# Six of the eight weight chunks of the last gate, and the gate's input, split into high and low parts

## The chip, the cores and the metric

The kernel runs on all 8 cores of one Trainium2 chip. Each core computes 128 of the 1024 rows of the sequence and needs no data from the others. The metric is the device time in microseconds (us) of the slowest core.

## The reference, cut to what matters

Two encoder layers work on x of 1024 x 1024. The first mixes tokens by retention, the second by sliding-window attention. Each then applies a squared-ReLU MLP, a layer norm, and adds an embedding that a sigmoid gate scales. The change lies in the last two lines of the second layer:

```
for i in range(DEPTH):
    h = retention_mixer(...) if i == 0 else swa_sink_mixer(...)
    x = layer_norm(alpha * x + h, ln_mix_g[i], ln_mix_b[i])
    x = layer_norm(alpha * x + sq_relu_mlp(x, mlp_w1[i], mlp_w2[i]), ln_ffn_g[i], ln_ffn_b[i])
    gate = jax.nn.sigmoid(x @ ple_w_gate[i])
    x = x + gate * (p[i] @ ple_w_proj[i])
```

## The kernel before, in words

**Chunks.** All weights come from memory in chunks of 128 partitions x 1024 numbers (512 KB), in the order of a list, CHUNKS. SyncE issues one transfer for each (line 623), into a slot of a ring of raw buffers, as soon as the chunk that held the slot is used. The last chunks of the list are the 32 of the second MLP's output weight (`down1`), two of `ple_w1` and eight of the last gate (`gate1`, numbered 0 to 7). Gate chunks 0 to 3 hold the columns 0 to 511 of `ple_w_gate`, 256 of its rows each; chunks 4 to 7 hold the columns 512 to 1023.

**Two ways of a product.** A chunk is either *split* or *direct* (function `direct`, line 92). Of a split chunk ScalarE writes a copy rounded to the type fp32r, the high part (line 1283), and VectorE the difference of raw and high, the low part (line 1654). The low part lets the raw slot go and lets TensorE begin. The other operand is split in the same way, and TensorE makes three fp32r products: high by high, high by low, low by high (lines 812, 815 and 818 in `w_form`). A direct chunk is multiplied raw, in fp32, by an operand that isn't split (line 827 in `w_direct`). TensorE does each such fp32 product in two passes, so the trace has two MATMUL records of it.

The high and low parts lie in a ring of six pairs of buffers at the end of the kernel. ScalarE may overwrite a pair once TensorE has begun the chunk behind the one that held it (semaphore `w_used`). ScalarE and VectorE each go through a fixed program in order: where their function `split(upto)` stands in it, they split every chunk up to that number.

**The end of the kernel.** TensorE ends `down1` with the left half of the columns first, then the right half. It multiplies `ple_w1` (two direct chunks). VectorE makes the layer norm in `token_norm`: the sum and its statistics of the left half (lines 2144 and 2148), then of the right half, the mean and variance (line 2152); ScalarE takes the root (line 1576); VectorE writes four normed quarters of 256 columns (lines 2158 and 2165). TensorE transposes each quarter (`x3_turn`, line 839), ScalarE copies it out of PSUM into `x3t` (line 1582). Then follows the gate, all of it direct: gate chunks 0 to 3 into one bank (line 827), with the transposes of the last two quarters between them; then all four chunks 4 to 7 for the columns 512 to 895 (line 1242, products of 384 columns), and once more for the last 128 columns (line 1242). ScalarE applies the sigmoid to each of these three parts (`GATES`, line 1630), VectorE multiplies and adds (lines 2245 and 2246), SyncE writes the part out (line 632).

Of the kernel before, what the change touches and what calls it, by code (L numbers as in the profile page):

```python
# [22 lines left out]
F32 = mybir.dt.float32  # L23
F32R = mybir.dt.float32r
ACT = mybir.ActivationFunctionType
ALU = mybir.AluOpType
# [3 lines left out]
P = 128  # L30
# [43 lines left out]
MASK_MORE = 4  # L74
PROBS = 3
FIRST_O, OPEN_O, FIRST = 4, 3, 4
RAW_FIRST, RAW_OUT, RAW_LATE = 8, 3, 3
TOK = WIN // 2
LAST_DOWN = (0, 2, 1, 3)
# [12 lines left out]
def direct(chunk):  # L92

    if chunk[0] == "w_o":
        return chunk[1] < 2 * FIRST_O
    return chunk[0] in ("ple_w0", "gate0", "ple_w1", "swa_kv", "swa_o", "gate1") or (chunk[0] == "up0" and chunk[1] < FIRST)


EARLY = 6
# [234 lines left out]
def build(nc, given, out):  # L334
    ctx = ExitStack()
    with ctx:
# [89 lines left out]
        qw = wide("qw", 9 * D, [P, GROUPS, 2 * OWN])  # L426
        xt1 = wide("xt1", 8 * D, [P, KT, 2, OWN], F32R)
        x3t = wide("x3t", 8 * D, [P, KT, OWN])
        prob = wide("prob", 10 * D, [P, PROBS, 4, KEYS])
        hsq = wide("hsq", 10 * D, [P, 2, HALF])  # L430
        pt = wide("pt", 8 * D, [P, 2, 4 * KEYS])
# [40 lines left out]
        def sem(name):  # L472
            return ctx.enter_context(nc.semaphore(name))
# [33 lines left out]
            sem(n) for n in ("max_done", "exp_done", "scale_done", "pt_done", "ot_done"))  # L507
        acc_set, mv_done, sd_done, x_normed, xt_hi, xt_lo = (
            sem(n) for n in ("acc_set", "mv_done", "sd_done", "x_normed", "xt_hi", "xt_lo"))
        hsq_done, ht_hi, ht_lo, gate_done, out_done, pp_done = (  # L510
            sem(n) for n in ("hsq_done", "ht_hi", "ht_lo", "gate_done", "out_done", "pp_done"))

# [204 lines left out]
        def _(pe):  # L717
# [105 lines left out]
            def w_direct(b, left, end, begin=False, between=None):  # L823

                w = direct_chunk()
                for a in range(2):
                    mm = pe.matmul(ps[:, b, :], left(a), w[:, a * HALF:(a + 1) * HALF], start=begin and a == 0,  # L827
                                   stop=end and a == 1)
                    if a == 0:
                        release(mm)  # L830
                        if between:
                            between()
                owed[0] += 1
                return mm
# [349 lines left out]
            def turn_x(name, first, c):  # L1184
                pe.wait_ge(x_normed, first + c + 1)
                turn((name, c), [acc[:, c * Q + j * P:c * Q + (j + 1) * P] for j in range(Q // P)])
# [40 lines left out]
                ple1(c)  # L1227
            turned_ahead("x3_turn", QUARTERS)
            b = bank(("gate1", 0))
            for c in range(QUARTERS):  # L1230
                pe.wait_ge(xt_hi, QUARTERS + c + 1)
                mm = w_direct(b, lambda a: x3t[:, 2 * c + a, :], c == QUARTERS - 1, c == 0)
                if c < 2:
                    turn_x("x3_turn", QUARTERS, 2 + c)
            mm.then_inc(bank_full[b], 1)

            slots = [direct_chunk() for c in range(KT // 2)]
            for i, part in enumerate(GATES[1:]):
                b, n = bank(("gate1", 1 + i)), part.stop - part.start
                for k in range(KT):  # L1240
                    at_ = k % 2 * HALF + part.start - HALF
                    mm = pe.matmul(ps[:, b, 0:n], x3t[:, k, :], slots[k // 2][:, at_:at_ + n], start=k == 0, stop=k == KT - 1)
                    if k < KT - 1:
                        release(mm)
                mm.then_inc(bank_full[b], 1)
            assert next(order, None) is None and started[0] == len(WEIGHTS) and taken[0] == len(DIRECT_STREAM)


# [1 line left out]
        def _(act):  # L1250
# [341 lines left out]
            for j in range(UPS + 1):  # L1592
# [25 lines left out]
                    split(NTH["down1", 4 * j - 1])  # L1618
                elif 0 < j < UPS:
                    split(AHEAD[NTH["down1", 4 * j - 1]])  # L1620
            split(len(WEIGHTS) - 1)
            root(1)
            ple1(0)
            turned("x3_turn", range(2))
            ple1(1)
            turned("x3_turn", range(2, QUARTERS))
            warm(ACT.Sigmoid)
            for c, h in enumerate(GATES):
                b = full(act, ("gate1", c))
# [4 lines left out]
        def _(dv):  # L1634
# [500 lines left out]
            def token_norm(n, jobs, name):  # L2135
# [4 lines left out]
                for c, job in enumerate(jobs):  # L2140
                    h = slice(c * HALF, (c + 1) * HALF)
                    x = ps[:, full(dv, job), :]
                    if n > 0:
                        chain(dv.scalar_tensor_tensor(out=acc[:, h], in0=acc[:, h], scalar=ALPHA, in1=x,
                                                      op0=ALU.mult, op1=ALU.add))
                        dv.sem_inc(free(job), 1)
                        x = acc[:, h]
                    st = dv.bn_stats(stats[:, c, :], x)
                    if n == c == 0:
                        split(first_up + 3)  # L2150
                chain(st)
                dv.bn_aggr(mv[:], stats[:].rearrange("p a b -> p (a b)")).then_inc(mv_done, 1)
                dv.wait_ge(mv_done, n + 1)
# [52 lines left out]
            for j in range(UPS + 1):  # L2206
# [29 lines left out]
                if j == UPS - 1:  # L2236

                    split(NTH["down1", 4 * j - 1])
                elif 0 < j < UPS:
                    split(AHEAD[NTH["down1", 4 * j - 1]])  # L2240
            split(len(WEIGHTS) - 1)
            token_norm(1, [("down1", c) for c in range(2)], "x3_turn")
            for c, h in enumerate(GATES):
                dv.wait_ge(gate_done, c + 1)
                chain(dv.tensor_tensor(gate1[:, h], gate1[:, h], pp1[:, h], ALU.mult))
# [107 lines left out]
```

## Time and profile before

| | us |
|---|---|
| runs without profile, three | 656.02, 656.03, 733.55 (median 656.03) |
| the profiled execution's own time | 656.28 |
| its span on the slowest core (core 6), first to last instruction | 654.5 |
| spans of the eight cores | 652.9 to 654.5 |

The profiled execution took 656.28 us, 1.8 us more than its span: what lies around the span is not in the trace. Times in the trace count from the start of the span. In a timeline each row has the start, the duration, the engine, the line of the program, what is written and read, and in brackets the idle time before it and who ended it. PE is TensorE, DVE VectorE, ACT ScalarE, SPq the queue on which SyncE issues transfers. The durations of PE records overlap, since matmuls are pipelined: what one costs in a row of them is the distance from its start to the start of the next.

### The profile page before, as it was taken

To read this page: it belongs to the slowest core of one execution; us is meant where nothing else is said; L and a number is where in the kernel's file an instruction comes from. 1 tells how busy PE (TensorE), PEld (TensorE's weight loads), DVE (VectorE), ACT (ScalarE), POOL (GpSimd) and SP (SyncE) were. 2 spreads that over 40 slices of the span, in tenths; PEclk is the share of its full clock that TensorE was granted. 3 is DMA by queue.
4 is the path that set the end of the run, shared out by engine and by line. 5 is a ranking of instruction groups with operands and counts; after the bars stand their busy time and mean duration, and the time that the engine had idled before them with its cause. 6 is when DMAs were issued, how large, how long until landed. Compare 5 with 4: busy or idle time off the path is not lost.

```text
span 654.5 us, 10085 instructions; the slowest of 8 cores (652.9 to 654.5 us)
## 1 busy us (share of the span) xinstructions
PE 648.8 (99%) x3792; PEld 587.9 (90%) x3792; DVE 459.8 (70%) x702; ACT 333.6 (51%) x535; POOL 60.8 (9%) x76
## 2 busy tenths in 40 slices
PE   9999999999999999999999999999999999999998
PEld 7888888999999999999999999999998657888864
DVE  4584452877628886787788887666287768999882
ACT  4432221466525544445377665555156567687742
POOL 0068461600000000000200000000000000000000
PEclk9999999999999999999999999999999999999999
DMA  8957426478721934799698576877298989999970
GB/s 258 309 164 230 101 96 112 124 204 228 230 83 55 287 128 129 219 285 263 157 303 279 181 234 197 259 227 227 79 295 263 326 296 308 335 329 322 335 258 32
DMA packets 40496, 143.19 MB, mean 219 GB/s; under 512 B 4800, under 2 KB 5616, under 8 KB 40448
## 3 DMA queue, kind: packets, MB, share of 16 engines
q1 hardware_dynamic: 38160, 135.55, 66.6%
q0 software_dynamic: 2288, 7.00, 4.6%
q8 instruction: 30, 0.49, 0.3%
q14 instruction: 18, 0.15, 0.1%
HBM read 141.22 MB, written 1.31 MB: 218 GB/s over the span
## 4 chain that ended last, share of the span: by engine, by line
PE 98%; DVE 1%; ACT 0%; issue 0%; DVEq 0%; ACTq 0%
PE ps L795 26%; PE ps L799 12%; PE ps L770 9%; PE ps L812 5%; PE ps L818 5%; PE ps L815 5%; PE ps L960 3%; PE ps L964 3%; PE ps L963 3%; PE ps L827 3%; PE ps L941 3%; PE ps L912 3%; PE ps L917 3%; PE ps L916 3%; PE ps L899 1%; PE ps L895 1%
## 5 line engine op out<-in xcount | busy, mean ns | idle before, releaser
L1283 ACT ACTIVATE wh<-raw 128x1024 fp32r<-128x1024 f32 x108 | 113.2, 1054 | 91.8 <-PE ps L795 59.5
L1654 DVE TENSOR_TENSOR wl<-raw,wh 128x1024 fp32r<-128x1024 f32 x108 | 134.5, 1257 | 28.9 <-ACT wh L1283 28.2
L795 PE MATMUL ps<-xw,wh 128*128 128x384 f32 x384 | 111.0, 361 | 0.0
L799 PE MATMUL ps<-xw,wl 128*128 128x192 f32 x384 | 96.4, 251 | 0.0
L799 PEld LDWEIGHTS ps<-xw,wl 128*128 128x128 f32 x384 | 73.3, 191 | 0.2
L795 PEld LDWEIGHTS ps<-xw,wh 128*128 128x128 f32 x384 | 72.1, 188 | 0.2
L795 PE MATMUL ps<-h,wh 128*128 128x384 f32 x208 | 60.1, 361 | 0.0
L799 PE MATMUL ps<-h,wl 128*128 128x192 f32 x208 | 52.5, 252 | 0.0
L799 PEld LDWEIGHTS ps<-h,wl 128*128 128x128 f32 x208 | 39.7, 191 | 0.0
L795 PEld LDWEIGHTS ps<-h,wh 128*128 128x128 f32 x208 | 39.0, 188 | 0.0
L912 PE MATMUL ps<-xs,wh 128*128 128x512 f32 x80 | 31.8, 397 | 0.0
L917 PE MATMUL ps<-xs,wl 128*128 128x512 f32 x80 | 31.6, 394 | 0.0
L916 PE MATMUL ps<-xs,wh 128*128 128x512 f32 x80 | 31.6, 394 | 0.0
L1297 ACT ACTIVATE lo_half<-ps 128x192 f32<-128x192 f32 x40 | 13.1, 327 | 23.6 <-PE ps L799 23.6
L960 PE MATMUL ps<-dec,wh 128*128 128x384 f32 x72 | 24.1, 335 | 0.0
L1654 DVE TENSOR_TENSOR wl_spin<-raw,wh_spin 128x1024 fp32r<-128x1024 f32 x17 | 20.8, 1221 | 4.7 <-ACT wh_spin L1283 4.7
L964 PE MATMUL ps<-dec,wl 128*128 128x384 f32 x72 | 23.8, 331 | 0.0
L963 PE MATMUL ps<-dec,wh 128*128 128x384 f32 x72 | 23.8, 330 | 0.0
L1333 ACT ACTIVATE us<-ps 128x384 fp32r<-128x384 f32 x16 | 7.8, 485 | 30.1 <-PE ps L964 30.1
L812 PE MATMUL ps<-wh,xt 128*128 128x512 f32 x54 | 22.2, 410 | 0.8 <-ACT xt L1582 0.6
L1755 DVE TENSOR_TENSOR us<-ps,us 128x384 fp32r<-128x384 f32 x16 | 8.9, 555 | 19.7 <-ACT us L1333 19.7
L1701 DVE TENSOR_TENSOR rot<-ps,sinb 128x512 f32<-128x512 f32 x8 | 5.5, 686 | 23.7 <-PE ps L917 23.2
(376 smaller groups left out, 1625.0 us busy)
## 6 DMA issues: line engine op xcount, KB each, us to landing
raw<-in_down SPq DMA_DIRECT2D x40, 512.0 KB, 5.4
raw<-in_up SPq DMA_DIRECT2D x31, 512.0 KB, 6.5
raw<-in_w_g SPq DMA_DIRECT2D x16, 512.0 KB, 4.4
raw<-in_x_tok SPq DMA_DIRECT2D x16, 512.0 KB, 5.7
raw<-in_w_v SPq DMA_DIRECT2D x16, 512.0 KB, 4.2
raw<-in_w_q SPq DMA_DIRECT2D x8, 512.0 KB, 9.9
raw_late<-in_up SPq DMA_DIRECT2D x8, 512.0 KB, 9.0
raw<-in_w_o SPq DMA_DIRECT2D x7, 512.0 KB, 10.5
```

The lines of the kernel that those rows point to most:

```text
L770: mm = pe.matmul(ps[:, b, 0:columns], w[:, k % KT * P:(k % KT + 1) * P], right(k), start=k == 0, stop=end)
L795: first = pe.matmul(ps[:, b, 0:2 * WIN], wh[s][:, w], x, start=k == 0, stop=False)
L799: mm = pe.matmul(ps[:, b, WIN:2 * WIN], wl[s][:, w], x[:, 0], start=False, stop=k == chunks * KT - 1)
L812: first = pe.matmul(ps[:, b, :], xh_, w_hi, start=begin and c == a == 0, stop=False)
L912: first = pe.matmul(ps[:, b, :], wh[s][:, w], xs[:, 0, k, cut], start=k == 0, stop=False)
L916: pe.matmul(ps[:, b, :], wh[s][:, w], xs[:, 1, k, cut], start=False, stop=False)
L917: mm = pe.matmul(ps[:, b, :], wl[s][:, w], xs[:, 0, k, cut], start=False, stop=k == KT - 1)
L960: first = pe.matmul(to, wh[s][:, w], hi, start=j == 0, stop=False)
L963: pe.matmul(to, wh[s][:, w], lo, start=False, stop=False)
L964: mm = pe.matmul(to, wl[s][:, w], hi, start=False, stop=j == JT - 1)
L1283: act.activation(wh[slot][:], raw[r][:], ACT.Copy).then_inc(raw_hi, 1)
L1654: dv.tensor_tensor(lo, src, hi.bitcast(F32), ALU.subtract).then_inc(raw_lo, 1)
```

## The change

The set of direct chunks loses the gate chunks 2 to 7 (`GATE_RAW` is 2), so these are split like others. A new buffer `x3s` holds the high and low part of the gate's input; ScalarE writes the high part from `x3t` (`gate_input_hi`), VectorE the low part (`gate_input_lo`). TensorE does the columns 0 to 511 with chunks 0 and 1 raw, then chunks 2 and 3 by three products each; both last transposes come behind gate chunk 0. The columns 512 to 895 are done by three products of 384 columns with the split chunks 4 to 7. The last 128 columns stay as they were, from the raw slots of chunks 4 to 7. The splits stand at new places in the programs of ScalarE and VectorE. The order in which chunks come from memory, their slots and the slots of all earlier chunks are the same as before.

```diff
+GATE_RAW = 2
@@ def direct(chunk)
-    return chunk[0] in ("ple_w0", "gate0", "ple_w1", "swa_kv", "swa_o", "gate1") or (chunk[0] == "up0" and chunk[1] < FIRST)
+    if chunk[0] == "gate1":
+        return chunk[1] < GATE_RAW
+    return chunk[0] in ("ple_w0", "gate0", "ple_w1", "swa_kv", "swa_o") or (chunk[0] == "up0" and chunk[1] < FIRST)
@@ buffers
+        x3s = wide("x3s", 0, [P, KT, 2, OWN], F32R)
@@ tensor
             b = bank(("gate1", 0))
+            for c in range(GATE_RAW):
+                pe.wait_ge(xt_hi, QUARTERS + c + 1)
+                w_direct(b, lambda a: x3t[:, 2 * c + a, :], False, c == 0)
+                if c == 0:
+                    for q in range(GATE_RAW, QUARTERS):
+                        turn_x("x3_turn", QUARTERS, q)
+            for c in range(GATE_RAW, QUARTERS):
+                pe.wait_ge(x3_lo, c - GATE_RAW + 1)
+                mm = w_form(b, 1, lambda a: own(x3s, 2 * c + a), begin=False, end=c == QUARTERS - 1)
+            mm.then_inc(bank_full[b], 1)
+
+            pe.wait_ge(x3_lo, QUARTERS - GATE_RAW + 1)
+            b, h = bank(("gate1", 1)), slice(GATES[1].start - HALF, GATES[1].stop - HALF)
             for c in range(QUARTERS):
-                pe.wait_ge(xt_hi, QUARTERS + c + 1)
-                mm = w_direct(b, lambda a: x3t[:, 2 * c + a, :], c == QUARTERS - 1, c == 0)
-                if c < 2:
-                    turn_x("x3_turn", QUARTERS, 2 + c)
+                s = chunk()
+                for a in range(2):
+                    x_hi_, x_lo_ = own(x3s, 2 * c + a)
+                    w_hi, w_lo = (w[s][:, a * HALF + h.start:a * HALF + h.stop] for w in (wh, wl))
+                    to, last = ps[:, b, 0:h.stop - h.start], c == QUARTERS - 1 and a == 1
+                    first = pe.matmul(to, x_hi_, w_hi, start=c == a == 0, stop=False)
+                    if a == 0:
+                        first.then_inc(w_used, 1)
+                    pe.matmul(to, x_hi_, w_lo, start=False, stop=False)
+                    mm = pe.matmul(to, x_lo_, w_hi, start=False, stop=last)
             mm.then_inc(bank_full[b], 1)
...
+            b, n = bank(("gate1", 2)), D - GATES[2].start
+            for k in range(KT):
+                w = raw[RAW_PLACE[CHUNKS.index(("gate1", QUARTERS + k // 2))][0]]
+                at_ = k % 2 * HALF + HALF - n
+                mm = pe.matmul(ps[:, b, 0:n], x3t[:, k, :], w[:, at_:at_ + n], start=k == 0, stop=k == KT - 1)
+            mm.then_inc(bank_full[b], 1)
@@ scalar
-            split(len(WEIGHTS) - 1)
+            def gate_input_hi(first, parts):
+                t = slice(Q // P * first, Q // P * (first + parts))
+                act.activation(x3s[:, t, 0, :], x3t[:, t, :], ACT.Copy).then_inc(x3_hi, 1)
+            split(NTH["down1", 4 * UPS - 1])
+            split(NTH["gate1", GATE_RAW + 2])
             root(1)
             ple1(0)
+            split(NTH["gate1", GATE_RAW + 3])
             turned("x3_turn", range(2))
             ple1(1)
-            turned("x3_turn", range(2, QUARTERS))
+            split(NTH["gate1", GATE_RAW + 4])
+            for c in range(GATE_RAW, QUARTERS):
+                turned("x3_turn", [c])
+                gate_input_hi(c, 1)
+            gate_input_hi(0, GATE_RAW)
+            split(len(WEIGHTS) - 1)
             warm(ACT.Sigmoid)
@@ vector, token_norm, behind the left half's bn_stats
+                    elif n == 1 and c == 0:
+                        split(NTH["gate1", GATE_RAW])
@@ vector, the end
+            def gate_input_lo(first, parts, nth):
+                t = slice(Q // P * first, Q // P * (first + parts))
+                dv.wait_ge(x3_hi, nth)
+                dv.tensor_tensor(x3s[:, t, 1, :], x3t[:, t, :], x3s[:, t, 0, :].bitcast(F32), ALU.subtract).then_inc(x3_lo, 1)
+            split(NTH["down1", 4 * UPS - 1])
+            token_norm(1, [("down1", c) for c in range(2)], "x3_turn")
+            split(NTH["gate1", GATE_RAW + 1])
+            gate_input_lo(GATE_RAW, 1, 1)
+            split(NTH["gate1", GATE_RAW + 2])
+            gate_input_lo(GATE_RAW + 1, 1, 2)
+            gate_input_lo(0, GATE_RAW, 3)
             split(len(WEIGHTS) - 1)
-            token_norm(1, [("down1", c) for c in range(2)], "x3_turn")
```

How instructions move. On TensorE, from the first gate product on, this stood before (raw_59 and raw_55 hold the gate chunks 0 and 1, raw_ot chunk 2, raw_window_65 chunk 3, raw_window_66 chunk 4, and so on; line 839 is a transpose):

```order
L827 MATMUL ps<-raw_59,x3t 128x512 x2
L839 MATMUL ps<-idt,acc 128x128 x2
L827 MATMUL ps<-raw_55,x3t 128x512 x2
L839 MATMUL ps<-idt,acc 128x128 x2
L827 MATMUL ps<-raw_ot,x3t 128x512 x2
L827 MATMUL ps<-raw_window_65,x3t 128x512 x2
L1242 MATMUL ps<-raw_window_66,x3t 128x384 x2
```

On TensorE this stands there after (lines 832 and 844 are the former 827 and 839; wh_73 and wl_74 hold the high and low part of gate chunk 2):

```order
L832 MATMUL ps<-raw_59,x3t 128x512 x2
L844 MATMUL ps<-idt,acc 128x128 x4
L832 MATMUL ps<-raw_55,x3t 128x512 x2
L817 MATMUL ps<-wh_73,x3s 128x512
L820 MATMUL ps<-wl_74,x3s 128x512
L823 MATMUL ps<-wh_73,x3s 128x512
```

The fourth quarter's transpose moved ahead of gate chunk 1, and behind that chunk the products of two parts begin. Each raw product of chunk 2 has become three; twelve stand for chunks 2 and 3. At the end of TensorE's program, where the products of 384 columns give over to the last 128 columns, this stands after (wh_113 is chunk 7):

```order
L1254 MATMUL ps<-wh_113,x3s 128x384
L1257 MATMUL ps<-wl_114,x3s 128x384
L1258 MATMUL ps<-wh_113,x3s 128x384
L1265 MATMUL ps<-raw_window_66,x3t 128x128 x2
L1265 MATMUL ps<-raw_window_67,x3t 128x128 x2
```

Twenty-four products of 384 columns stand where eight raw ones stood; the last eight products, of 128 columns, are unmoved.

On VectorE, from the statistics of the left half on, after (line 1687 is the low part of a chunk, the former 1654; rows with line 2193 and 2200 are the norm's, as before):

```order
L2181 BN_STATS stats<-acc 128x6
L1687 TENSOR_TENSOR wl_74<-raw_ot,wh_73 128x1024
L2177 SCALAR_TENSOR_TENSOR acc<-acc,ps 128x512
```

and, behind the norm's last quarter, where before only the three parts' last products and sums followed:

```order
L2200 SCALAR_TENSOR_TENSOR acc<-acc,rstd,ln_148 128x256
L1687 TENSOR_TENSOR wl_53<-raw_window_65,wh_50 128x1024
L2280 TENSOR_TENSOR x3s<-x3t,x3s 128x2x128
L1687 TENSOR_TENSOR wl_54<-raw_window_66,wh_51 128x1024
L2280 TENSOR_TENSOR x3s<-x3t,x3s 128x2x128
L2280 TENSOR_TENSOR x3s<-x3t,x3s 128x4x128
L1687 TENSOR_TENSOR wl_52<-raw_window_67,wh_49 128x1024
L1687 TENSOR_TENSOR wl_spin<-raw_queries,wh_spin 128x1024
L1687 TENSOR_TENSOR wl_114<-raw_heads,wh_113 128x1024
```

One low part moved in between the two halves' statistics, and five of them with three pieces of the input's low part stand behind the norm.

On ScalarE, from the last split of `down1` to the last sigmoid's table, after (line 1304 is the high part, 1597 the root, 1603 the copy into x3t, 1645 the input's high part):

```order
L1304 ACTIVATE wh_51<-raw_window_66 128x1024
L1597 ACTIVATE sd<-mv,eps 128x1
L1441 ACTIVATE pp_141<-ps 128x512
L1304 ACTIVATE wh_49<-raw_window_67 128x1024
L1603 ACTIVATE x3t<-ps 128x256 x2
L1441 ACTIVATE pp_141<-ps 128x512
L1304 ACTIVATE wh_spin<-raw_queries 128x1024
L1603 ACTIVATE x3t<-ps 128x256
L1645 ACTIVATE x3s<-x3t 128x2x128
L1603 ACTIVATE x3t<-ps 128x256
L1645 ACTIVATE x3s<-x3t 128x2x128
L1645 ACTIVATE x3s<-x3t 128x4x128
```

The high parts of gate chunks 2, 3 and 4 now stand ahead of the root (the last of them is the first row), chunk 5 between the root's successor and the first transposed quarter, chunk 6 ahead of the third quarter, and chunk 7 behind the last row shown.

## Rows read from the trace of the kernel before

**Rows 1.** The page: span, TensorE's busy time, the clock slices and the chain's shares.

```profile
span 654.5 us, 10085 instructions; the slowest of 8 cores (652.9 to 654.5 us)
...
PE 648.8 (99%) x3792; PEld 587.9 (90%) x3792; DVE 459.8 (70%) x702; ACT 333.6 (51%) x535; POOL 60.8 (9%) x76
...
PEclk9999999999999999999999999999999999999999
...
PE 98%; DVE 1%; ACT 0%; issue 0%; DVEq 0%; ACTq 0%
```

**Rows 2.** Timeline of TensorE, the gate: start, duration, engine, line, operation.

```profile
637.03 1.95 PE L827 MATMUL ps<-raw,x3t 128*128 128x512 f32 x4
...
642.70 1.88 PE L827 MATMUL ps<-raw_window,x3t 128*128 128x512 f32 x4
644.41 2.74 PE L1242 MATMUL ps<-raw_window,x3t 128*128 128x384 f32 x8
...
649.57 1.05 PE L1242 MATMUL ps<-raw_window,x3t 128*128 128x128 f32 x8
```

**Rows 3.** Timeline of TensorE, split products of 512 columns, behind a transpose and in steady work.

```profile
594.74 0.47 PE L812 MATMUL ps<-wh_spin,xt 128*128 128x512 f32 x1
595.05 0.39 PE L815 MATMUL ps<-wl_spin,xt 128*128 128x512 f32 x1
...
600.36 0.40 PE L812 MATMUL ps<-wh,h 128*128 128x512 f32 x1
...
602.93 0.39 PE L818 MATMUL ps<-wh,h 128*128 128x512 f32 x1
```

**Rows 4.** Timeline of TensorE, split products of 384 columns in the retention stage.

```profile
239.68 0.34 PE L963 MATMUL ps<-dec,w_window 128*128 128x384 f32 x1
...
240.38 0.34 PE L964 MATMUL ps<-dec,w_window 128*128 128x384 f32 x1
```

**Rows 5.** Timeline of ScalarE from the last split of `down1` to the first sigmoid.

```profile
627.46 1.05 ACT L1283 ACTIVATE wh<-raw_residual 128x1024 fp32r<-128x1024 f32 x1
634.70 0.29 ACT L1576 ACTIVATE sd<-mv,eps 128x1 f32<-128x1 f32 x1 [6.18 <-DVE mv L2152]
634.90 0.58 ACT L1420 ACTIVATE pp<-ps 128x512 f32<-128x512 f32 x1
636.54 0.38 ACT L1582 ACTIVATE x3t<-ps 128x256 f32<-128x256 f32 x1 [1.07 <-PE ps L839]
...
639.24 0.38 ACT L1582 ACTIVATE x3t<-ps 128x256 f32<-128x256 f32 x1 [0.90 <-PE ps L839]
...
641.66 1.28 ACT L1259 ACT_TABLE_LOAD   x1
...
644.61 0.60 ACT L1630 ACTIVATE gate<-ps 128x512 f32<-128x512 f32 x1 [1.45 <-PE ps L827]
```

**Rows 6.** Timeline of VectorE from the last split of `down1` to the last sum.

```profile
629.12 1.22 DVE L1654 TENSOR_TENSOR wl<-raw_residual,wh 128x1024 fp32r<-128x1024 f32 x1
630.25 0.68 DVE L2144 SCALAR_TENSOR_TENSOR acc<-acc,ps 128x512 f32<-128x512 f32 x1
631.08 0.69 DVE L2148 BATCH_NORM_STATS2 stats<-acc 128x6 f32<-128x512 f32 x1
632.89 0.69 DVE L2144 SCALAR_TENSOR_TENSOR acc<-acc,ps 128x512 f32<-128x512 f32 x1 [1.12 <-PE ps L818]
...
638.05 0.48 DVE L2165 SCALAR_TENSOR_TENSOR acc<-acc,rstd,ln 128x256 f32<-128x256 f32 x1
645.24 0.69 DVE L2245 TENSOR_TENSOR gate<-gate,pp 128x512 f32<-128x512 f32 x1 [6.70 <-ACT gate L1630]
...
652.19 0.29 DVE L2246 TENSOR_TENSOR acc<-acc,gate 128x128 f32<-128x128 f32 x1
```

**Rows 7.** Transfers of gate chunks 3 to 5: issues in SyncE's timeline, then to landing.

```profile
612.78 3.71 SPq L623 DMA_DIRECT2D raw_window<-in_gate  x3
...
raw_window<-in_gate SPq DMA_DIRECT2D x3, 512.0 KB, 17.2
```

More of the change, by code:

```diff
@@ L509, in build @@
             sem(n) for n in ("acc_set", "mv_done", "sd_done", "x_normed", "xt_hi", "xt_lo"))
+        x3_hi, x3_lo = sem("x3_hi"), sem("x3_lo")
         hsq_done, ht_hi, ht_lo, gate_done, out_done, pp_done = (
@@ L1229, in _ @@
             b = bank(("gate1", 0))
-            for c in range(QUARTERS):
-                pe.wait_ge(xt_hi, QUARTERS + c + 1)
-                mm = w_direct(b, lambda a: x3t[:, 2 * c + a, :], c == QUARTERS - 1, c == 0)
-                if c < 2:
-                    turn_x("x3_turn", QUARTERS, 2 + c)
-            mm.then_inc(bank_full[b], 1)
[L1237 to L1245, printed above, removed]
+            for c in range(GATE_RAW):
[4 more added lines that the diff above has]
+                        turn_x("x3_turn", QUARTERS, q)
```

## The prediction

> **What bounds the kernel now.** I read the page first. TensorE is busy for 648.8 of 654.5 us, its granted clock is in the top tenth in all 40 slices, and the chain that ended last is 98% TensorE [rows 1]. So time is won only by taking work or a wait off TensorE, or off the short tail behind it. Then I read the three timelines of the last 25 us, because the change touches nothing earlier: the slots, the transfers and the splits up to the last `down1` chunk are the same.
>
> TensorE's timeline shows a gate without a gap [rows 2]. A raw chunk against 512 columns takes 1.71 us (642.70 to 644.41, four records, 0.43 us each). The products of 384 columns take 5.16 us (644.41 to 649.57, 16 records, 0.32 us each). ScalarE has nothing between its last split at 627.46 and the root at 634.70: it waits 6.18 us for the variance [rows 5]. VectorE is idle 1.12 us between the two halves' statistics, for TensorE, and 6.70 us between the norm's end and the first gate part [rows 6]. These are the holes into which the splits go.
>
> **What TensorE no longer does.** Gate chunks 2 and 3 raw: 2 x 1.71 = 3.42 us. Chunks 4 to 7 raw on 384 columns: 5.16 us. Together 8.58 us [rows 2].
>
> **What it does instead.** Split products of 512 columns begin 2.57 us apart over 11 steps (600.36 to 602.93), so 0.234 us each [rows 3]. Twelve of them are 2.80 us. Behind fp32 work the first takes 0.31 us until the next begins (594.74 to 595.05) instead of 0.234 [rows 3]; I add 0.08 us once. Products of 384 columns are shown by the retention stage: four steps in 0.70 us (239.68 to 240.38), 0.175 us each [rows 4]; 24 of them are 4.20 us. Together 7.08 us. TensorE's own gain is 8.58 - 7.08 = **1.50 us**: 0.54 on the first part, 0.96 on the second. The last 128 columns and both `ple_w1` chunks are unchanged. The retention stage gives two products in a row the same moving operand kind and other weights, as here, but its streams are other buffers; the bounds for the 24 products are half the spacing of the raw records here, 24 x 0.161 = 3.87 us, and the spacing of 512 columns, 24 x 0.234 = 5.6 us. That is a gain between 0.1 and 1.8 us; I take the row with the same width.
>
> The Trainium skill has a formula for this spacing (TensorE: Matmul & The Clock Gate, section "Back-to-back issue gap"): an isolated product of N columns costs N/2.4 + 2.5 ns at the full clock, 216 ns for 512 and 162 ns for 384 columns. The trace doesn't agree: 234 and 175 ns, both 8% longer. By the formula the gain would be a rival, below.
>
> **Does each part arrive in time?** I walk the new programs with the old durations.
>
> Transfers: the chunks 3 to 5 are issued from 612.78 on, the last of the three within 3.71 us of it, and take 17.2 us to landing [rows 7]. So chunk 3 is there at 630.0 and chunk 5 by 633.7 at the latest; chunk 4 lies between, at about 632. ScalarE makes the high parts of 2, 3 and 4 in its idle stretch, the last by 633.0, 1.7 us ahead of the root at 634.70. Queued behind these waits are the root, the copy of `ple_w1`, and all copies of x; so this is the one place where a late transfer would cost the norm. Chunk 5 starts at 635.5, behind the copy at 634.90, and ends at 636.5; the first transposed quarter comes at 636.54 [rows 5]. It costs nothing, or 0.05 us. Chunk 6 fits ahead of 639.24 in the same way: the copy of the second `ple_w1` half ends some 0.9 us before that, so it could delay that quarter by 0.1 us, but quarter 2 is needed later than before (below).
>
> VectorE: the low part of chunk 2 takes 1.22 us [rows 6] and stands in a gap of 1.12 us. Two operations without a wait between them begin sooner than the first one's recorded end (629.12 to 630.25, 1.13 us apart where the record is 1.22 long [rows 6]), so I count 0; the bound is 0.10 us on the norm. From the norm's end at 638.53 on: the low part of chunk 3 until 639.7; then it waits for ScalarE's high part of quarter 2 of the input. That piece has no row: a copy of 256 columns from PSUM takes 0.38, of 1024 from the chip's memory 1.05 us [rows 5]; I take 0.40 and both ends for the range. ScalarE copies quarter 2 out at 639.24 to 639.62 and ends its high part at 640.1. VectorE's low part of 256 columns: the nearest row is 0.48 us for 256 columns [rows 6], upper bound 0.69, the length for 512. It ends at 640.6. TensorE wants it behind chunk 1, which is where chunk 3 began less one raw chunk: 642.70 - 1.71 = 640.99. Margin 0.4 us. Then the low parts of chunk 4 (until 641.8) and of quarter 3 (642.2); TensorE wants quarter 3 at 640.99 + 0.08 + 6 x 0.234 = 642.5. Margin 0.3 us. The low part of quarters 0 and 1 ends at 642.9, and TensorE wants it at 643.9. Behind it stand chunks 5, 6 and 7, done at 644.0, 645.2 and 646.3; TensorE wants them at 643.9 + 1.05 per chunk: 644.9, 646.0 and 647.0. VectorE needs 1.13 us for a chunk of which TensorE makes 1.05 us of work, so the margin shrinks from 0.9 to 0.7 us and never closes. ScalarE's high part of chunk 7 needs TensorE to have begun chunk 2 (640.99) and starts at 641.3; the sigmoid's table (1.28 us [rows 5]) is then loaded by 643.9, when the first part is full.
>
> **The tail.** TensorE is done 1.5 us earlier. VectorE's product for the first part, at 645.24 before, now waits for the last low part, 646.3: that part is written out 1 us later than before, but the second part needs VectorE only from about 648.7 on, so nothing waits. The last sum begins at 650.7 instead of 652.19 [rows 6], and the last transfer is the same.
>
> **Sum.** 656.28 - 1.50 = 654.8 us for the profiled execution. The median of the runs shown is 0.25 us lower, so I forecast 654.6 us. Its own range takes the gain of 0.1 to 1.8 us: 654.2 to 655.9.
>
> **Rivals.**
>
> *The cover is too thin.* The margins of 0.4 and 0.3 us are the smallest. If the input's pieces take 0.6 and 0.69 us, chunk 3's products wait about 0.5 us, and with a late low part of a chunk 0.7: 655.2 to 655.8. For it: three engines hand over in turn. Against it: the rows of both engines repeat to 0.01 us.
>
> *The products are not faster here.* If a product of two parts behind raw work stayed near 0.287 us for 512 columns (a third of a raw pair), nothing would change: 656.0. Against it: `down1` just ahead runs at 0.234.
>
> *Slower, by the root.* ScalarE now waits for the transfers of chunks 2 to 4 with the root behind them. A landing of chunk 4 later than 634.70 - 1.05 = 633.65 delays the norm, and TensorE with it, by the same time. From 635.15 on, 3.2 us later than in this trace, the kernel is slower than before; with a landing 5 us later than here it is 656.0 + 1.8 = 657.8 us. Against it: 17.2 us to landing in this trace, and TensorE was never seen to wait for these chunks.
>
> *The larger gain.* With 0.216 and 0.162 us per product the new work would be 12 x 0.216 + 24 x 0.162 = 6.48 us and the gain 2.1 us: 653.9 us. This is the formula of the Trainium skill named above. All rows of this trace speak against it.
>
> **How the numbers follow.** Forecast 0.76; cover too thin 0.10; no faster products 0.05; slower by the root 0.04; larger gain 0.05. The range takes in the rivals on both sides and the spread of undisturbed runs, 0.25 us: 653.8 to 656.2. About 2% (13 us) is what a measurement of this kernel can tell from no change, and no case comes near it: faster by more 0.01, within 0.98, slower by more 0.01.
>
> **What would show it.** In the changed profile: split products of 384 columns 0.175 us apart, the first part's bank full 0.5 us earlier against the norm's end, the root at the same distance from the variance, VectorE's low parts ending ahead of TensorE's use, no idle time of TensorE between 637 and its end. A wait of TensorE on lines 817 or 1254, or of the root behind a split, would show a step wrong; so would a gain that lies in another stage.

## The result, and the profile after

The changed kernel takes 654.16 us (median of 10 runs, 653.88 to 654.63), the kernel before 655.82 us (median of 8 runs, 655.29 to 656.23). Two more runs of before (733.55 and 753.95 us) and nearly all of the first eight experiments' had cores at a lower granted clock, whatever the kernel, so they are left out here, and a median near 675 us below compares only with before's of that kind (675.99 us for the first four experiments, 676.16 for the next four). The ratio is 0.9976, with a 95% interval of 0.9966 to 0.9985: a gain of 1.0 to 2.2 us, 0.24% in the middle. Forecast was 654.6 us. By the bound of 2% this is no change, as forecast, but the interval excludes 1.

The spans of the cores went from 652.9 to 654.5 us to 650.8 to 652.4 us. The page of the profiled execution:

```profile
span 652.4 us, 10132 instructions; the slowest of 8 cores (650.8 to 652.4 us)
...
PE 646.7 (99%) x3804; PEld 589.6 (90%) x3804; DVE 467.8 (72%) x711; ACT 340.8 (52%) x544; POOL 60.8 (9%) x76
...
PE 97%; DVE 2%; ACT 0%; issue 0%; DVEq 0%; ACTq 0%
```

Beside [rows 1], TensorE's products are busy 2.1 us less, its weight loads 1.7 us more, VectorE 8.0 and ScalarE 7.2 us more. TensorE's share of the chain went from 98% to 97%, VectorE's from 1% to 2%. The chain of waits at the end of the changed kernel, in order of time (start, duration, what):

```profile
631.27 1.12 DVE wl L1687
...
636.72 1.78 PE ps L832 x4
638.50 0.44 PE ps L844 x4
638.93 1.72 PE ps L832 x4
640.65 0.23 PE ps L817
...
643.22 0.23 PE ps L823
643.45 0.18 PE ps L1254
...
647.47 0.17 PE ps L1258
647.65 1.80 PE ps L1265 x16
649.45 0.02 issue
649.47 0.29 ACT gate L1663
...
649.78 0.30 DVE gate L2292
...
650.10 0.29 DVE acc L2293
```

Each new piece of work can be read off this chain. Chunks 2 and 3: twelve products from 640.65 to 643.45, 2.80 us. Columns 512 to 895: 24 products from 643.45 to 647.65, 4.20 us. The last 128 columns: 1.80 us. No piece between 636.72 and 649.45 belongs to another engine. The same chain of before shows 3.44 us for chunks 2 and 3 and 6.96 us for both last parts:

```profile
641.14 3.44 PE ps L827 x8
644.58 6.96 PE ps L1242 x32
```

VectorE's timeline after, from the gap between the statistics on [rows 6]:

```profile
630.58 0.69 DVE L2181 BATCH_NORM_STATS2 stats<-acc 128x6 f32<-128x512 f32 x1
631.19 1.21 DVE L1687 TENSOR_TENSOR wl<-raw_ot,wh 128x1024 fp32r<-128x1024 f32 x1
632.41 0.69 DVE L2177 SCALAR_TENSOR_TENSOR acc<-acc,ps 128x512 f32<-128x512 f32 x1
...
633.97 0.21 DVE L2187 BATCH_NORM_AGGREGATE mv<-stats 128x2 f32<-128x12 f32 x1
...
639.70 0.43 DVE L2280 TENSOR_TENSOR x3s<-x3t,x3s 128x256 fp32r<-128x256 f32 x1 [0.51 <-ACT x3s L1645]
640.04 1.22 DVE L1687 TENSOR_TENSOR wl<-raw_window,wh 128x1024 fp32r<-128x1024 f32 x1
641.18 1.02 DVE L2280 TENSOR_TENSOR x3s<-x3t,x3s 128x256 fp32r<-128x256 f32 x2
...
644.39 1.22 DVE L1687 TENSOR_TENSOR wl<-raw_heads,wh 128x1024 fp32r<-128x1024 f32 x1
```

The low part of chunk 2 fits into the gap, with nothing to spare: from the left half's statistics to the right half's sum it is 1.83 us (630.58 to 632.41), and it was 1.81 before [rows 6], but the chain now names this low part (its row at 631.27) where it named TensorE before. The low part of quarter 2 of the input (quarters count from 0) is ready at 640.13, TensorE uses it at 640.65; the last low part ends at 645.61, and chunk 7 is used at 646.61.

**The measure of the experiments.** The time of a run depends on the opening too, where the cores differ. So I read a stretch on every core: from the start of the variance (BATCH_NORM_AGGREGATE) to the start of VectorE's last sum of 128 columns. Before: 17.74 us on all eight cores (634.45 to 652.19 on the slowest). After: 16.13 to 16.15 us (633.97 to 650.10 on the slowest). The gain in it is 1.59 to 1.61 us on every core. In each experiment the eight cores of the profiled execution agree in it within 0.04 us, where nothing else is said.

### The profile page after: what moved, and what is told of

The parts are those of the page before. It is cut to its first block, busy times and chain, and to the rows that moved or that the text cites. A ratio compares the mean times of both kernels' runs of the same rounds, so it can differ in the third digit from the quotient of the medians.

```text
span 652.4 us, 10132 instructions; the slowest of 8 cores (650.8 to 652.4 us)
## 1 busy us (share of the span) xinstructions
PE 646.7 (99%) x3804; PEld 589.6 (90%) x3804; DVE 467.8 (72%) x711; ACT 340.8 (52%) x544; POOL 60.8 (9%) x76
## 4 chain that ended last, share of the span: by engine, by line
PE 97%; DVE 2%; ACT 0%; issue 0%; DVEq 0%; ACTq 0%
PE ps L800 26%; PE ps L804 12%; PE ps L775 9%; PE ps L817 5%; PE ps L823 5%; PE ps L820 5%; PE ps L965 3%; PE ps L969 3%; PE ps L968 3%; PE ps L946 3%; PE ps L917 3%; PE ps L921 3%; PE ps L922 3%; PE ps L832 3%; PE ps L900 2%; PE ps L904 1%
```

## The experiments

**The second part alone.** Gate chunks 2 and 3 raw, 4 to 7 split.

```diff
-        return chunk[1] < GATE_RAW
+        return chunk[1] < QUARTERS
...
-            for c in range(GATE_RAW):
+            for c in range(QUARTERS):
                 pe.wait_ge(xt_hi, QUARTERS + c + 1)
...
```

ScalarE and VectorE make the high and low parts of chunks 2 and 3 no more.

> Gate chunks 0 to 3 are raw as before the change, only chunks 4 to 7 are split and only the columns 512 to 895 are done by products of two parts. The measure is the stretch from the start of the variance (BATCH_NORM_AGGREGATE) to the start of VectorE's last sum on the slowest core: 17.74 us before, 16.13 us after the change. Theory (TensorE's own work in each part): the 384-column part gives 5.16 - 4.20 = 0.96 us, so the stretch is 16.78 us and the time about 655.0 us where before has 655.95. Rival (the saving needs both parts, or half of it lies outside the gate): a stretch above 17.2 us or under 16.4 us.

Stretch 16.80 to 16.81 us on all cores, median 675.12 us. The 384-column part gives 0.94 us.

**The first part alone.** Chunks 2 and 3 split, 4 to 7 raw with the code of before.

```diff
-        return chunk[1] < GATE_RAW
+        return not GATE_RAW <= chunk[1] < QUARTERS
...
```

> Only gate chunks 2 and 3 are split; chunks 4 to 7 are raw as before the change, for both the 384 and the 128 columns. Theory: the 512-column part gives 3.44 - 2.80 = 0.64 us, so the stretch from the variance to the last sum is 17.10 us (17.74 before, 16.13 after), time about 655.3 us. With the 0.08 us that I had added for the step from fp32 to fp32r work it would be 17.18 us. Rival (the two parts aren't additive): a sum of this gain and that of the run with the second part only that differs from 1.61 us by over 0.2 us.

Stretch 17.08 to 17.10 us, median 675.48 us: 0.65 us. The two parts add up to 1.59 of 1.61 us; within 0.02 us they are independent. The 0.08 us for the step from fp32 to fp32r isn't there: with it the stretch would have been 17.18 us.

**The low part of chunk 2 behind the norm.**

```diff
-                    elif n == 1 and c == 0:
-                        split(NTH["gate1", GATE_RAW])
```

> The changed kernel, but the low part of gate chunk 2 isn't made in VectorE's 1.1 us gap between the two halves' statistics; it stands behind the norm, ahead of that of chunk 3. Everything behind it on VectorE moves by 1.14 us. In the changed kernel's trace the input's low part of quarter 2 ends 0.5 us and that of quarter 3 0.45 us ahead of its use, chunk 7's low part 1.0 us ahead. Theory (cover thin but real): TensorE waits about 0.1 us at chunk 2 and again about 0.1 to 0.2 us at chunk 3, the 384-column part is fed in time; stretch 16.3 to 16.5 us (16.13 in the changed kernel). Rival 1 (VectorE is the bound as soon as the gap isn't used): a full 1.14 us, 17.3 us. Rival 2 (ample cover): 16.13 us, no wait.

Stretch 16.52 to 16.55 us, just above the expected range, median 674.67 us. The use of the gap is worth 0.40 us, not the 1.14 of the low part. TensorE's timeline of core 1 shows both places. From the start of raw chunk 1 to the second split product it is 2.27 us (637.68 to 639.95), in the changed kernel 1.95 (638.77 to 640.72): 0.32 us lost at chunk 2, where I had expected 0.1. From there to the second product of chunk 3 it is 1.48 us instead of 1.40: 0.08 us lost at chunk 3.

```profile
637.68 1.88 PE L832 MATMUL ps<-raw,x3t 128*128 128x512 f32 x4
...
639.95 0.39 PE L820 MATMUL ps<-wl,x3s 128*128 128x512 f32 x1
...
641.12 0.47 PE L817 MATMUL ps<-wh,x3s 128*128 128x512 f32 x1
641.43 0.39 PE L820 MATMUL ps<-wl,x3s 128*128 128x512 f32 x1
```

**The high parts of chunks 5 and 6 ahead of the root.**

```diff
-            split(NTH["gate1", GATE_RAW + 2])
+            split(NTH["gate1", GATE_RAW + 4])
             root(1)
```

> The changed kernel, but ScalarE makes the high parts of gate chunks 5 and 6 too ahead of the root, so the root waits for the landing of chunk 6. By the issue times and 17.4 us to landing chunk 6 is there about 0.1 us before the variance and its high part ends 0.8 us behind it. Theory (my rival slower by the root is a real mechanism, one us of lateness costs one us): the stretch from the variance to the last sum grows from 16.13 to about 16.9 us, the root waits in the trace for the high part, and half of the change's gain is gone. Rival (the norm's end isn't on the path, TensorE has slack there): the stretch stays within 0.1 us of 16.13.

The expectation failed on seven cores: 16.12 to 16.14 us, median 674.55 us. There chunk 6 landed sooner than I had worked out: on core 0 its transfer took 15.8 us, where I had reckoned with 17.4. On core 4 it took 17.2 us, and there the stretch is 16.51 us:

```profile
633.45 1.06 ACT L1304 ACTIVATE wh_spin<-raw_queries 128x1024 fp32r<-128x1024 f32 x1 [0.23 <-DMA raw_queries<-in_gate]
634.41 0.28 ACT L1597 ACTIVATE sd<-mv,eps 128x1 f32<-128x1 f32 x1
```

The root began 0.78 us behind the variance (633.63) instead of 0.24, 0.54 us late, and the stretch grew by 0.38: the price of a late root, on one core.

**The last 128 columns split too.**

```diff
-                mm = pe.matmul(ps[:, b, 0:n], x3t[:, k, :], w[:, at_:at_ + n], start=k == 0, stop=k == KT - 1)
+                pe.matmul(ps[:, b, 0:n], x_hi_, w_hi, start=k == 0, stop=False)
+                pe.matmul(ps[:, b, 0:n], x_hi_, w_lo, start=False, stop=False)
+                mm = pe.matmul(ps[:, b, 0:n], x_lo_, w_hi, start=False, stop=k == KT - 1)
...
```

> The changed kernel, but the last 128 columns too are done by three products of two parts each (24 of 128 columns) in place of the raw ones (16 records 0.1125 us apart, 1.80 us). Theory (a product of two parts has a floor): in the retention and MLP stages a pair of 384 and 192 columns begins 0.288 us apart, of which 384 columns take 0.175, so 192 columns take about 0.11 us and not the 0.088 that their width would give; 128 columns then take about 0.11 us too, 24 of them 2.6 us, and the stretch from the variance to the last sum grows from 16.13 to about 16.9 us. Rival (time goes by width, 0.058 us for 128 columns, as from 512 to 384): 1.4 us, stretch 15.7 us, and leaving these columns raw was a loss.

Stretch 16.97 to 16.99 us: 0.85 us lost, median 675.11 us, as expected. TensorE's timeline on core 0, three products in steps of 0.11 us:

```profile
646.71 0.27 PE L1269 MATMUL ps<-wl,x3s 128*128 128x128 f32 x1
646.82 0.27 PE L1270 MATMUL ps<-wh,x3s 128*128 128x128 f32 x1
646.93 0.28 PE L1268 MATMUL ps<-wh,x3s 128*128 128x128 f32 x1
```

A product of 128 columns costs as much as a raw record of 128 columns (1.80/16 = 0.11 us), and three stand for two. By width, from the 0.175 us of 384 columns, it would be 0.058.

**The root waits for chunk 7.**

```diff
+            n7 = CHUNKS.index(("gate1", 2 * QUARTERS - 1))
+            act.wait_ge(raw_in[RAW_PLACE[n7][0]], 16 * (RAW_NTH[n7] + 1))
             root(1)
```

> The changed kernel, with one wait more on ScalarE: the root waits until gate chunk 7 has landed (no work added). Root behind variance is 0.25 us in the changed kernel. In the last run with two more high parts ahead of the root only one core had a late root (0.78 us behind the variance, 0.53 more), and its stretch grew by 0.38 us. Theory (a late root costs its lateness less about 0.15 us of slack ahead of the transposes): on each core the stretch is 16.13 us + (root behind variance - 0.25) - 0.15. By the issue times chunk 7 lands 1.2 us behind the variance on an undisturbed chip, so about 0.8 us more, and less where transfers are quicker. Rival (no price, the norm has slack): 16.13 us on all cores.

Inconclusive on the price: all cores 16.11 to 16.13 us, the root 0.30 to 0.31 us behind the variance, 0.06 later than without this wait. The same 0.06 us on all eight cores can hardly be a transfer's doing, so in this execution even chunk 7, the last of all, had landed ahead of the root on every core, and chunk 4 was in no danger.

**The transposes where they were.**

```diff
-                if c == 0:
-                    for q in range(GATE_RAW, QUARTERS):
-                        turn_x("x3_turn", QUARTERS, q)
+                turn_x("x3_turn", QUARTERS, GATE_RAW + c)
```

> The changed kernel with the transposes where they stood before the change: quarter 3's behind gate chunk 1 and not behind chunk 0. Its copy, its high part and its low part come 1.7 us later. By the walk quarter 3's low part is then done about 642.05 on the slowest core's clock, when TensorE wants it at 642.1. Theory: no wait or one under 0.2 us, stretch 16.13 to 16.3 us. Rival (the move of the transpose is what makes the first part's gain possible): TensorE waits 0.5 us or more, stretch above 16.6 us.

Stretch 16.47 to 16.48 us, between both: 0.34 us of the gain hang on the transpose's new place. TensorE begins chunk 3 some 0.24 us late (640.96 to 641.43 from product to product instead of 0.23), and its first step is 0.34 us instead of 0.23. VectorE waits 0.38 us for ScalarE's high part of quarter 3, which I had put too early:

```profile
640.95 1.21 DVE L2278 TENSOR_TENSOR x3s<-x3t,x3s 128x256 fp32r<-128x256 f32 x2 [0.38 <-ACT x3s L1643]
```

**One chunk more.** Gate chunk 1 split too.

```diff
-GATE_RAW = 2
+GATE_RAW = 1
...
+            gate_input_hi(1, 1)
             ple1(1)
             split(NTH["gate1", 6])
```

> The changed kernel with gate chunk 1 split too (GATE_RAW is 1): chunk 1's low part takes the gap between the statistics, chunk 2's moves behind the norm. TensorE's own gain is 1.72 - 1.40 = 0.32 us more; VectorE has 1.14 us more to do behind the norm and some 0.1 us for a fourth piece of the input. Theory (VectorE's low parts end 1.0 us ahead of TensorE's last use in the changed kernel, so the next chunk uses this up): TensorE waits about 0.2 us in the 384-column part, stretch 15.95 to 16.1 us. Rival 1 (cover still ample): 15.81 us. Rival 2 (each further low part costs its full 1.14 us less 0.32): 16.9 us.

Theory and both rivals missed: 17.80 to 17.81 us. ScalarE and TensorE on core 0:

```profile
638.57 1.06 ACT L1304 ACTIVATE wh<-raw_queries 128x1024 fp32r<-128x1024 f32 x1 [1.11 <-PE ps L817]
...
640.02 0.42 ACT L1645 ACTIVATE x3s<-x3t 128x256 fp32r<-128x256 f32 x1
```

```profile
640.95 0.50 PE L817 MATMUL ps<-wh,x3s 128*128 128x512 f32 x1 [1.32 <-DVE x3s L2281]
```

Seven split chunks in a ring of six pairs: chunk 6's pair comes free one chunk later, when TensorE begins chunk 1. ScalarE waits 1.11 us for that with the third quarter's copy queued behind it, then TensorE waits 1.32 us for the third quarter's low part.

**The root one us late.** A copy without use is put in between the variance and the root.

```diff
                 act.wait_ge(mv_done, n + 1)
+                if n == 1:
+                    act.activation(halves(hsq[:]), halves(hsq[:]), ACT.Copy)
```

> The changed kernel with one copy of 128x1024 put in on ScalarE between its wait for the variance and the root; its result isn't used. It makes the root 0.95 to 1.05 us later than the 0.25 us behind the variance that it has now. The run in which the root waited for chunk 7's landing said nothing: chunk 7 was there in time on all eight cores and the stretch stayed 16.13 us. Theory (a late root costs its lateness less 0.15 us): root 1.25 us behind the variance, stretch 16.9 to 17.0 us. Rival (no price, or a part of it only, as TensorE has the ple_w1 products to do): 16.1 to 16.5 us.

The root begins 1.21 us behind the variance (633.06 to 634.27 on core 0), 0.97 late, and the stretch is 16.91 to 16.94 us, 0.80 more. So a late root does cost its lateness less some 0.17 us, as on core 4 above (0.54 late, 0.38 more):

```profile
633.31 1.06 ACT L1598 ACTIVATE hsq<-hsq 128x1024 f32<-128x1024 f32 x1 [3.35 <-DVE mv L2189]
634.27 0.28 ACT L1599 ACTIVATE sd<-mv,eps 128x1 f32<-128x1 f32 x1
```

**One chunk more, chunk 6's high part later.**

```diff
             ple1(1)
-            split(NTH["gate1", 6])
```

> Gate chunk 1 is split too, as in the run with one more chunk, but ScalarE's high part of chunk 6 stands behind the input's pieces and no longer ahead of the third quarter. In that run the high part of chunk 6 had to wait 1.11 us for TensorE to begin chunk 1, since with seven split chunks in a ring of six pairs its pair comes free one chunk later, and the third quarter's copy stood behind it: TensorE was idle 1.32 us and the stretch was 17.81 us. Theory (that wait alone was the loss): the stretch is now what I had worked out before, 15.95 to 16.1 us, against 16.13 in the changed kernel, with TensorE waiting about 0.2 us for low parts in the 384-column part. Rival (VectorE is the bound): a stretch above 16.4 us, waits of TensorE for every chunk's low part.

The long wait is gone (17.81 to 16.35 us), but the stretch of 16.34 to 16.36 us is 0.22 more than the changed kernel and not less; the ratio to before is 0.998 (0.997 to 0.999). The stretch lies between my theory (up to 16.1) and the rival (above 16.4), but the rival's mechanism is what the trace shows. VectorE works without a gap from 638.75 on and hands over late at nearly every chunk: on TensorE the first step is 0.34 and 0.30 us instead of 0.23 at chunks 2 and 3, and 0.26 instead of 0.175 at chunks 4, 6 and 7:

```profile
644.13 0.42 PE L1254 MATMUL ps<-wh,x3s 128*128 128x384 f32 x1
644.39 0.34 PE L1257 MATMUL ps<-wl,x3s 128*128 128x384 f32 x1
```

It adds up at the last chunk. The low part of chunk 7 ends 12.51 us behind the variance (645.18 on core 0, the variance at 632.67); in the changed kernel it is 11.64 (645.61 and 633.97), 1.00 us ahead of its use at 12.64. With chunk 1 split, TensorE would want it 0.32 us sooner, at 12.32, and it comes 0.19 us later than that.

**The changed kernel again**, as it is.

> The changed kernel as it is, once more beside before on one chip. The stretch is 16.13 us on every core (17.74 before), and the median is 1.6 us under before's: 0.9976 of it. Rival (part of the 1.8 us between the first two medians lies in the opening, where cores differ by 1.2 us from run to run): a difference of the medians between 1.2 and 2.0 us with the same stretch.

Stretch 16.12 to 16.14 us on every core; median 654.16 us of seven runs beside 655.74 us of fifteen, 1.58 us less, ratio 0.9974 (0.9964 to 0.9985). The medians differ by what the stretch differs (1.60 to 1.62), so nothing of the gain need lie in the opening.

**GpSimd makes one low part.** As the run with chunk 6's high part later, with chunk 5's low part on GpSimd.

```diff
+            pool.wait_ge(raw_hi, SPLITS_UPTO[n5])
+            pool.wait_ge(x_normed, 2 * QUARTERS)
+            pool.tensor_tensor(wl[s5][:], raw[RAW_PLACE[n5][0]][:], wh[s5][:].bitcast(F32), ALU.subtract).then_inc(pp_done, 1)
```

> Gate chunks 1 to 7 are split as in the last such run (stretch 16.35 us), but GpSimd makes chunk 5's low part, from the norm's end on; VectorE has 1.14 us less to do. GpSimd's nearest row is 2.27 us for 512 columns of the same kind of operation beside VectorE, so 1024 take about 4.5 us and end 9.1 us behind the variance; TensorE wants chunk 5 at 10.2. In that earlier stage VectorE's low parts took 1.35 to 1.68 us instead of 1.22 while GpSimd worked. Theory (VectorE is the bound there, and what GpSimd takes off it is partly given back by slower operations beside it): TensorE's 0.32 us more are partly kept, stretch 15.9 to 16.2 us. Rival (GpSimd slows VectorE by as much as it takes off): 16.35 us or more.

The rival held, and worse: 18.06 to 18.09 us on six cores, 19.08 and 19.45 on cores 6 and 7; ratio 1.002 (1.001 to 1.0029), 0.2% slower than before. GpSimd, VectorE and TensorE on core 0:

```profile
637.09 2.44 POOL L722 TENSOR_TENSOR wl_spin<-raw_window,wh_spin 128x1024 fp32r<-128x1024 f32 x1 [317.33 <-DVE acc L2204]
```

```profile
637.19 3.42 DVE L1691 TENSOR_TENSOR wl<-raw_ot,wh 128x1024 fp32r<-128x1024 f32 x1
640.53 0.41 DVE L2284 TENSOR_TENSOR x3s<-x3t,x3s 128x256 fp32r<-128x256 f32 x1
```

```profile
641.00 0.50 PE L821 MATMUL ps<-wh,x3s 128*128 128x512 f32 x1 [1.79 <-DVE x3s L2284]
```

VectorE's operation that began 0.10 us behind GpSimd's took 3.42 us instead of 1.22, 2.20 more, as if it had stood until GpSimd's was nearly done. The input's low part queued behind it came late, and TensorE waited 1.79 us for that.

Core 6 lost 1.0 us more in another way, the one that I had named as the late root. Its gate chunks 2 and 3 to 5 took 20.1 us and 18.4 us (the median of the three) to land in this execution, against 17.2 in [rows 7], and ScalarE waited for each up to chunk 4, whose high part stands ahead of the root. ScalarE on core 6:

```profile
631.68 1.06 ACT L1308 ACTIVATE wh<-raw_ot 128x1024 fp32r<-128x1024 f32 x1 [0.95 <-DMA raw_ot<-in_gate]
...
634.22 1.06 ACT L1308 ACTIVATE wh<-raw_window 128x1024 fp32r<-128x1024 f32 x1 [0.23 <-DMA raw_window<-in_gate]
635.19 0.28 ACT L1601 ACTIVATE sd<-mv,eps 128x1 f32<-128x1 f32 x1
```

The variance began at 633.85, so the root came 1.34 us behind it instead of 0.24, 1.10 late, and the stretch is 1.0 us longer than on the six cores. Its granted clock stayed at 1.00. Core 7's 1.4 us are of the clock, shown in the last section.

## Why the prediction was right

**What bounds.** Right. The gain is work taken off TensorE in the gate, and each part alone gave its own share.

**The sum.** 1.50 us predicted, 1.61 measured in the stretch. The columns 512 to 895: 0.96 predicted; the chain has 5.16 - 4.20 = 0.96, the run of its own 0.94. The spacing of 0.175 us from the retention stage held to the digit; the bounds had been 0.161 and 0.234. Chunks 2 and 3: 0.54 predicted, 0.64 in the chain and 0.65 in the run of its own. This is the term that was mis-sized. I had taken 3.42 us for two raw chunks, where the chain has 3.44. And I had added 0.08 us for the step from fp32 to fp32r work: a first product whose next one starts 0.31 us later, not 0.234 [rows 3]. That misread the trace of before. The product stood behind four transposes, and the records overlap. The chain of that place in the kernel before has no such cost:

```profile
594.54 0.44 PE ps L839 x4
594.98 0.23 PE ps L812
595.21 0.23 PE ps L815
```

The four transposes take 0.44 us, as they do at 638.50 in the changed kernel, and the first product takes 0.23 us like every other.

**The formula as a rival.** The Trainium skill (TensorE: Matmul & The Clock Gate, "Back-to-back issue gap") gives N/2.4 + 2.5 ns for an isolated product. The changed kernel's split products were 233 and 175 ns apart, not 216 and 162, and the gate gave 1.61 us and not 2.1. Nor did they stay near the 0.287 us of the rival in which they are no faster.

**Every part in time.** Right: TensorE never waited for a low part. The margins predicted at the four places were 0.4, 0.3, 0.9 and 0.7 us; on the slowest core the first two were 0.5 (640.13 against 640.65) and about 0.45, chunk 5's was 1.2 (643.34 against 644.51) and chunk 7's 1.0 us. So the cover was thin as forecast, and a little thicker than forecast. The unpriced pieces, 0.42 and 0.43 us, were near the values taken (0.40 and 0.48). The gap between the statistics was counted as free and cost 0.02 us; without its use 0.40 us would be lost. That three engines hand over so closely was shown by small displacements: the old place of one transpose costs 0.34 us, one chunk more costs 0.22 us.

**The rival of the late root.** The mechanism is real: 0.97 us late cost 0.80. I had put its price at the full lateness; about 0.17 us of it is slack. In the two profiled executions of the changed kernel it did not occur: the root came 0.24 to 0.25 us behind the variance on all sixteen cores, as before. In the two runs in which it had to wait for chunk 6 or 7 as well, it was late for a transfer on one core of sixteen. But landing varies to the bad side too. On core 6 of the last run a chunk took 20.1 us and the root came 1.10 us late, and what then decides is the chunk whose high part stands ahead of the root, as it does in the changed kernel. So the rival belongs to single cores in single executions, and how often it comes wasn't measured.

**The price of thin cover.** I had put it at 655.2 to 655.8 us, for waits of about 0.5 us, and 0.7 with a late low part. Added to 654.6, these waits give 655.1 to 655.3; 655.8 comes out only if both are added together.

**The size of the whole.** The medians differ by 1.66 us, in the repeat by 1.58, the stretch by 1.61. Forecast was 654.6 us and measured 654.16. Of these 0.44 us the gain itself makes up 0.11. About 0.2 came from the starting value: the three runs that I had gave 656.03 us, the eight comparable ones 655.82. The rest is rounding and spread.

The profiled spans differ by 2.1 us; the remaining 0.5 us lies ahead of the gate, where the kernels do the same (the variance starts at 634.45 before and 633.97 after on the slowest cores). On these two cores TensorE begins its first raw product at 6.61 and 6.39 us, which is 0.22 of it, and from there to the variance it is 627.84 and 627.58 us, which is 0.26. Both vary as much between the cores of the one execution of before: 5.53 to 6.80 us, and 626.9 to 627.8. So the 2.1 us of the spans is the gain of 1.6 and a difference between two executions, and it is by chance that it equals the 2.1 us of the formula's rival.

## What to carry to other kernels

Where TensorE bounds and operands are fp32, three products of split parts beat the raw one (0.70 against 0.86 us at 512 columns, 0.53 against 0.65 at 384), but lose at 128 (0.34 against 0.23). Put the splitting where the other engines wait. How many chunks to split is not settled by the pace of a single one: VectorE needs 1.14 us for a chunk of which TensorE makes 1.05 us of work at 384 columns, and chunks 4 to 7 still gained 0.94 us, because there was a margin to use up. Add up both engines' times to the last chunk: with 1.00 us of margin there, one chunk more took 0.87 us of it on VectorE and 0.32 on TensorE, and cost 0.22. An early copy queued ahead of an urgent one is a wait on the ring as well as on the data: count again which buffer it takes when the number of split chunks changes.

## What the runs showed of the hardware

**VectorE and GpSimd hold each other up.** With one operation of 1024 columns on GpSimd, VectorE's low part took 3.42 us instead of 1.22. The Trainium skill (SBUF — State Buffer, "Who interferes with whom") says that a VectorE instruction with two inputs in SBUF, the cores' on-chip memory, contends with a GpSimd instruction that reads SBUF, that they share ports by an exclusive lock, and that "Issue order, not op shape, decides who blocks." This trace agrees: 1.22 + 2.20 us, beside an operation of 2.44 us that began 0.10 us ahead.

The opening of the kernel before, on core 0, looks milder, and I had taken my expectation from there:

```profile
57.88 1.29 POOL L659 TENSOR_TENSOR kr<-kr,rot 128x512 f32<-128x512 f32 x1 [1.41 <-DVE rot L1702]
59.13 2.27 POOL L660 TENSOR_TENSOR kr<-kr,rot 128x512 f32<-128x512 f32 x1
```

```profile
58.90 1.35 DVE L1654 TENSOR_TENSOR wl<-raw,wh 128x1024 fp32r<-128x1024 f32 x1
...
60.80 1.68 DVE L1654 TENSOR_TENSOR wl<-raw,wh 128x1024 fp32r<-128x1024 f32 x1 [0.28 <-ACT wh L1283]
```

GpSimd's 512 columns took 1.29 us, and 2.27 where VectorE's operation had begun 0.23 us ahead; VectorE's took 1.68 where it began 0.60 us ahead of the end of GpSimd's. So the 2.27 us held a wait of some 1 us, which is why the 4.5 us expected for 1024 columns were 2.44, and VectorE's 1.68 us was the end of a wait that can be 2.20 us long.

**The clock after a wait.** On core 7 of that run the granted clock fell behind a wait of 1.78 us of TensorE: busy time by engine in stretches, with the clock in the column behind POOL:

```profile
core 7: us, PE busy (x) PEld busy (x) DVE busy (x) ACT busy (x) POOL busy (x), PEclk, DMA share, GB/s
641.10:642.50 1.40, 1.40 (x6) 1.04 (x6) 1.40 (x3) 0.81 (x1) 0.00 (x0) 1.00 0.00 0
642.50:645.30 2.80, 2.80 (x9) 2.17 (x8) 2.67 (x5) 1.74 (x3) 0.00 (x0) 0.50 0.00 0
```

For 2.8 us TensorE ran at 1.2 GHz and its products of 512 columns were 0.43 us apart. The other seven cores had the same wait, 1.8 us, and kept 1.00 (2.4 GHz), as all cores did behind the wait of 1.32 us in the run with one more chunk. So a wait of this length can cost its length and then over 1 us more, on some cores: 19.45 against 18.07 us of stretch. It is not rare: in each of the nine comparable executions of this kernel one or two cores show the mean clock of 0.997 that core 7 shows here, and their spans are 1.4 us longer than the others' (655.3 against 653.8 us); in those of the changed kernel no core is under 0.999.

**A restart behind a wait costs.** Where TensorE had waited for another engine, the first step of split products was longer by 0.07 to 0.11 us (0.30 to 0.34 instead of 0.234, 0.26 instead of 0.175), and the chain shows it too: in the run with the old transposes the first product of chunk 3 takes 0.50 us there and the next 0.23, and in the run with chunk 6's high part later that of chunk 2 takes 0.36. Behind transposes the first step between starts is 0.31 us too, without a wait, but there no time is lost. In the run with the old transposes it is 2.17 us from the start of raw chunk 1 to the second split product of chunk 2 (637.86 to 640.03 on core 0): 1.72 for the chunk, 0.22 for two transposes and 0.23 for the first product. Read what a product costs over a whole row of them or from the chain, not from one step between starts at a change of work.
